# A decoder-layer kernel on eight cores: two edge tokens get a load of their own, and two loads swap places

## The chip, the cores and the metric

The kernel runs on the 8 cores of one Trainium2 chip. Each core has a TensorE (PE, matmuls), a VectorE (DVE), a ScalarE (ACT), a GpSimd (POOL) and a SyncE (SP) that here mostly issues DMAs; all of them read and write the core's own memory, and TensorE writes only into eight banks of PSUM (`ps`). The cores do not wait for each other in this program. The metric is the device time of one execution in microseconds (us), and the slowest core sets it.

## The reference, cut to what matters

The layer computes for 1,024 prompt tokens (and a few sample tokens) of width 1,024:

```python
xp = xp + 0.5 * swiglu_ffn(xp, ffn1_norm, ffn1_w_gate, ffn1_w_up, ffn1_w_down)
# ... latent attention + convolution, cross attention, then a second FFN
def swiglu_ffn(x, g, w_gate, w_up, w_down):
    h = rmsnorm(x, g)
    return (jax.nn.silu(h @ w_gate) * (h @ w_up)) @ w_down     # D_FF = 2816 = 22 chunks of 128
```

Everything is float32. The change touches only how the very first piece of this, `h @ w_gate` and `h @ w_up` for the first chunk of 128 hidden columns, gets going.

## The kernel before

Every core computes the first FFN for all 1,032 tokens (1,024 prompt tokens and 8 of its sample row). TensorE wants the model dimension on the partitions, so each tile of 128 tokens that arrives by DMA (`x_in`) is turned by eight 128x128 transposes on TensorE (`x_turned`, L1553) and copied from PSUM to `x_res` by VectorE (L2421). The 1,032 tokens are worked on in four **windows** of 258 (`QW`), q = 0 to 3. A window of 258 does not fit two tiles of 128: window 0 needs tiles 0 and 1 and the first two tokens (256 and 257) of tile 2.

Each float32 product is made of three matmuls, high x high, high x low, low x high (L820, L823, L824). For that ScalarE writes the rounded "high" half of each operand: `op_hi` for tokens, one instruction per window and per 128 model rows (L558, eight per window), and `home_hi` for weights (`plain_high`, L962). VectorE writes the "low" half `op_lo` (L563, eight per window) and GpSimd the low half of the weights, `home_lo` (L1226). A weight unit u holds half of the 128-column gate (u = 0, 1) or up (u = 2, 3) weights; `products(u, q)` is the twelve matmuls of unit u on window q. Those of unit u wait for that unit's low half (`unit_known`).

The order of work in the opening is written out by hand, for each engine separately:

- SP issues the loads: identity, one gain row, tiles 0 and 1, gate weights, tile 2, tiles 3 and 4 as one load of 1 MB, up weights, tile 5, the sample rows (called tile 8), tiles 6 and 7.
- TensorE turns tiles 0, 1, 2, then does `products(0,0)`, turns 3 and 4, does `products(1,0)`, turns 5, does `products(2,0)` and `products(3,0)`, turns 8 and 6, and goes on with window 1: `products(0,1)`, `products(1,1)`, tile 7, and so on. A tile's turn waits until the tile two places ahead of it has been copied out of the same PSUM banks (`X_AFTER`): tile 6 waits for the copy of tile 5.
- VectorE copies the tiles of a window (`X_OF_WINDOW`), then makes the eight lows of that window, then copies the tiles of the next. So the copy of tile 5 stands behind the lows of window 1.
- ScalarE takes the squares of tiles 0 and 1 (L572), the highs of gate units 0 and 1, waits for the copy of the last tile of window 0, makes its eight highs, then the highs of up units 2 and 3, the squares of tiles 2 and 3, the highs of window 1, the squares of tiles 4 and 5, the highs of window 2, and so on.

After the opening the kernel works through the remaining chunks, almost all of it matmuls.

Of the kernel before, what the change touches and what calls it, by code (L numbers as in the profile page):

```python
# [23 lines left out]
P = 128  # L24
CORES = 8
D_MODEL = 1024
# [11 lines left out]
CONV_DIM = 512  # L38
# [28 lines left out]
KC = D_MODEL // P  # L67
QT = SEQ // P
HW = T // 2
QW = T // 4  # L70
# [113 lines left out]
def hybrid_layer(nc, a, o):  # L184
    ctx = ExitStack()
    with ctx:
        limit = nc.sbuf_usable_end

        def at(name, shape, off, dt=F32):
            size = 4  # L190
            for s in shape[1:]:
                size *= s
            assert off % 4 == 0 and off + size <= limit, (name, off, size, limit)
            return nc.alloc_sbuf_tensor_at(name, shape, dt, offset=off)
# [13 lines left out]
        x_res = put("x_res", [P, KC, T])  # L208
# [7 lines left out]
        ident = put("ident", [P, P])[:, :]  # L216
# [9 lines left out]
        x_in_off = rest + 5 * 32 * HW  # L226
        x_in = at("x_in", [P, QT + 1, D_MODEL], x_in_off)
        vrows = at("vrows", [N_G, P], x_in_off + 4096 * (QT + 1))
        cwrows = at("cwrows", [CONV_WIDTH, CONV_DIM], x_in_off + 4096 * (QT + 1) + 512)
        ops_off = rest  # L230
        op_hi, op_lo, op_v = {}, {}, {}
        for n, name in enumerate(("A22", "A11", "S3", "A21", "A12", "S1", "S2")):
# [176 lines left out]
        ps = ctx.enter_context(nc.psum_tensor("ps", [P, 8, 512], F32))  # L409
        sems = {}  # L410

        def sem(name):
            if name not in sems:
                sems[name] = ctx.enter_context(nc.semaphore(name))
            return sems[name]
# [6 lines left out]
        x_parts = [sem("x_in%d" % n) for n in range(5)]  # L422
        x_landed = [sem("x_in5"), sem("x_in6")]
        xt_done, xt_dve = sem("xt_done"), sem("xt_dve")
        steps = Steps(nc.vector, sem("dve_chain"))
        def past(view, n):
            return view[0], view[1] + n
# [882 lines left out]
        X_TURNS = [0, 1, 2, 3, 4, 5, 8, 6, 7]  # L1310
        X_BANKS = {i: ((4, 5), (6, 7))[n % 2] for n, i in enumerate(X_TURNS)}
        X_AFTER = {i: X_TURNS[n - 2] for n, i in enumerate(X_TURNS) if n >= 2}
        X_OF_WINDOW = [(0, 1, 2), (3, 4), (5, 8, 6), (7,)]
        X_LOADS = [((0,), x_parts[0]), ((1,), x_parts[1]), ((2,), x_parts[2]), ((3, 4), x_parts[3]), ((5,), x_parts[4]), ((8,), x_landed[1]),
                   ((6, 7), x_landed[0])]

        def x_taken(i):
            return xt_dve, 2 * (X_TURNS.index(i) + 1)
# [105 lines left out]
        def _(sp):  # L1424
            sp.dma_start(ident, a["const"][:, C_IDENT:C_IDENT + P]).then_inc(const_in, 16)
            sp.dma_start(vrows[G_FFN1:G_FFN1 + 8, :], a["ffn1_norm"].rearrange("a (k p) -> (a k) p", p=P)).then_inc(const_in, 16)
            for n, (tiles, landed) in enumerate(X_LOADS):
                i = tiles[0]
                if i == QT:
                    sp.dma_start(x_in[0:NS, i, :], a["x_sample"]).then_inc(landed, 16)  # L1430
                else:
                    sp.dma_start(x_in[:, i:i + len(tiles), :],
                                 a["x_prompt"][0, i * P:(i + len(tiles)) * P, :].rearrange("(t p) d -> p t d", p=P)).then_inc(landed, 16)
                if n == 1:
                    ffn1.gate_load(sp, 0)
                elif n == 3:
                    ffn1.up_load(sp, 0)
            sp.dma_start(ones, a["const"][:, C_ONES:C_ONES + P]).then_inc(tables_in, 16)
            for n in range(HALF_PAGES):
# [104 lines left out]
        def _(pe):  # L1544
            def x_turned(i):
                c0, w = TOK[i]
                pe.wait_ge(*next((landed, 16) for tiles, landed in X_LOADS if i in tiles))
                if i in X_AFTER:
                    pe.wait_ge(*x_taken(X_AFTER[i]))
                for b, bank in enumerate(X_BANKS[i]):  # L1550
                    for k in range(4):
                        f0 = (4 * b + k) * P
                        mm = pe.transpose(ps[:, bank, k * P:k * P + w], x_in[0:w, i, f0:f0 + P], ident[0:w, 0:w])  # L1553
                    mm.then_inc(xt_done, 1)

            def first_row_turned():
                pe.transpose(ps[:, 0, 0:8], vrows[0:8, :], ident[0:8, 0:8]).then_inc(xt_done, 1)

# [9 lines left out]
            def opening():  # L1568
                def products(u, q, planes=range(KH), starts_unit=False):
                    ffn1.plain_products(pe, 0, u, q, None, planes, starts_unit)  # L1570
                pe.wait_ge(const_in, 16 * 2)
                first_row_turned()
                for i in range(3):
                    x_turned(i)
                pe.wait_ge(gains_in, 1)
                ffn1.unit_known(pe, 0, 0)
                products(0, 0, starts_unit=True)
                x_turned(3)
                x_turned(4)
                ffn1.unit_known(pe, 0, 1)  # L1580
                products(1, 0)
                x_turned(5)
                ffn1.unit_known(pe, 0, 3)
                products(2, 0)
                products(3, 0)
                x_turned(8)
                x_turned(6)
                products(0, 1)
                products(1, 1)
                x_turned(7)  # L1590
                products(2, 1)
                products(3, 1)
                pe.wait_ge(*x_taken(7))
                rows_turned()
                for q in (2, 3):
                    products(0, q)
                for q in (2, 3):
                    products(1, q, starts_unit=(q == 2))
                ffn1_n.spread(pe)
                pe.wait_ge(gains_in, 3)  # L1600
                for u in (2, 3):
                    for q in (2, 3):
                        products(u, q, starts_unit=(q == 2))
                pe.wait_ge(tables_in, 16)
# [548 lines left out]
        def _(act):  # L2153
# [10 lines left out]
            def first_opening():  # L2164
                ffn1_n.squares(act, 0)
                ffn1_n.squares(act, 1)
                ffn1.plain_high(act, 0, 0)
                ffn1.plain_high(act, 0, 1)
                for q in range(4):
                    act.wait_ge(*x_taken(X_OF_WINDOW[q][-1]))  # L2170
                    for k in range(KC):
                        ffn1_n.high(act, q, k)
                    if q == 0:
                        ffn1.plain_high(act, 0, 2)
                        ffn1.plain_high(act, 0, 3)
                    for i in ((2, 3), (4, 5), (8, 6, 7), ())[q]:
                        ffn1_n.squares(act, i)
                ffn1_n.spread_root(act)
                ffn1_n.factors(act)
                ffn1.plain_high(act, 1, 0)  # L2180
                ffn1.plain_high(act, 1, 1)
# [229 lines left out]
        def _(dve):  # L2411
# [4 lines left out]
            for q in range(4):  # L2416
                for n, i in enumerate(X_OF_WINDOW[q]):
                    c0, w = TOK[i]
                    for b, bank in enumerate(X_BANKS[i]):
                        dve.wait_ge(xt_done, 2 * X_TURNS.index(i) + b + 2)  # L2420
                        dve.tensor_copy(x_res[:, 4 * b:4 * b + 4, c0:c0 + w],  # L2421
                                        ps[:, bank, :].rearrange("p (k n) -> p k n", k=4)[:, :, 0:w]).then_inc(xt_dve, 1)
                if q == 0:
                    dve.wait_ge(gains_in, 1)
                for k in range(KC):
                    ffn1_n.low(dve, q, k)
# [371 lines left out]
```

## Time and profile before

| | us |
|---|---|
| median of 3 runs | 1118.79 |
| the runs | 1118.72, 1118.79, 1251.03 |
| the profiled execution | 1118.41 |
| its span, slowest core (core 2) | 1116.6 |
| spans of the 8 cores | 1111.6 to 1116.6 |
| TensorE busy | 1083.2 (97%) |
| VectorE, ScalarE, GpSimd busy | 593.1 (53%), 403.7 (36%), 525.2 (47%) |

The span is counted on one core from its first to its last instruction; the execution's time is 1.8 us more. A busy TensorE here is one that works through queued matmuls. Only in the first fortieth of the span is its busy share as low as 5 tenths; after that it stays at 8 or 9 tenths until the last slice, so what the opening costs is read in the first 30 us.

### The profile page before, as it was taken

To read this page: it belongs to the slowest core of one execution; us is meant where nothing else is said; L and a number is where in the kernel's file an instruction comes from. 1 tells how busy PE (TensorE), PEld (TensorE's weight loads), DVE (VectorE), ACT (ScalarE), POOL (GpSimd) and SP (SyncE) were. 2 spreads that over 40 slices of the span, in tenths; PEclk is the share of its full clock that TensorE was granted. 3 is DMA by queue.
4 is the path that set the end of the run, shared out by engine and by line. 5 is a ranking of instruction groups with operands and counts; after the bars stand their busy time and mean duration, and the time that the engine had idled before them with its cause. 6 is when DMAs were issued, how large, how long until landed. Compare 5 with 4: busy or idle time off the path is not lost.

```text
span 1116.6 us, 21464 instructions; the slowest of 8 cores (1111.6 to 1116.6 us)
## 1 busy us (share of the span) xinstructions
PE 1083.2 (97%) x8847; PEld 1049.0 (94%) x8847; DVE 593.1 (53%) x1328; ACT 403.7 (36%) x853; POOL 525.2 (47%) x386
## 2 busy tenths in 40 slices
PE   5999999999999999998999999999999999999997
PEld 5999999999999999998999999989878899899997
DVE  4685454535535444448788788971578712222202
ACT  5663333333333433334344434633543232220001
POOL 1167676876876867778788977720010000000000
PEclk9999999999999999998999999999999999999999
DMA  7111144153243333366654451438076257979970
GB/s 221 35 55 40 59 114 114 58 141 88 80 121 86 105 95 105 101 195 161 213 164 124 130 172 28 113 111 207 1 230 185 77 175 217 292 203 292 300 254 20
DMA packets 134867, 152.99 MB, mean 137 GB/s; under 512 B 4488, under 2 KB 113613, under 8 KB 133234
## 3 DMA queue, kind: packets, MB, share of 16 engines
q1 hardware_dynamic: 134177, 146.82, 45.3%
q0 software_dynamic: 448, 4.72, 1.4%
q8 instruction: 70, 1.15, 0.4%
q14 instruction: 26, 0.21, 0.1%
q10 hardware_dynamic: 146, 0.09, 0.0%
HBM read 131.12 MB, written 19.57 MB: 135 GB/s over the span
## 4 chain that ended last, share of the span: by engine, by line
PE 90%; DVE 3%; DMA 3%; ACT 1%; POOL 1%; issue 1%; SPq 0%; DVEq 0%; ACTq 0%; POOLq 0%
PE ps L865 12%; PE ps L860 12%; PE ps L864 12%; PE ps L2115 7%; PE ps L939 5%; PE ps L942 5%; PE ps L943 5%; PE ps L2131 4%; PE ps L1995 3%; PE ps L1762 3%; PE ps L1758 2%; PE ps L1668 2%; DMA f_raw<-in_ffn_w_up 2%; PE ps L1818 1%; PE ps L820 1%; PE ps L824 1%
## 5 line engine op out<-in xcount | busy, mean ns | idle before, releaser
L865 PE MATMUL ps<-op_hi_S,home_lo 128*128 128x258 f32 x640 | 181.3, 283 | 0.0
L860 PE MATMUL ps<-op_hi_S,home_hi 128*128 128x258 f32 x640 | 180.9, 283 | 0.3 <-ACT st_copy L1037 0.3
L864 PE MATMUL ps<-op_lo_S,home_hi 128*128 128x258 f32 x640 | 180.4, 282 | 0.0
L939 PE MATMUL ps<-g_hi,home_hi 128*128 128x258 f32 x560 | 159.7, 285 | 5.0 <-DVE x_res L1189 3.8
L942 PE MATMUL ps<-g_lo,home_hi 128*128 128x258 f32 x560 | 159.3, 284 | 0.0
L943 PE MATMUL ps<-g_hi,home_lo 128*128 128x258 f32 x560 | 159.0, 284 | 0.0
L1140 DVE TENSOR_TENSOR ps<-st_copy,ps 128x258 f32<-128x258 f32 x120 | 49.9, 429 | 189.5 <-PE ps L865 153.5
L865 PE MATMUL ps<-op_hi_A,home_lo 128*128 128x258 f32 x480 | 135.9, 283 | 0.0
L860 PE MATMUL ps<-op_hi_A,home_hi 128*128 128x258 f32 x480 | 135.7, 283 | 0.0
L864 PE MATMUL ps<-op_lo_A,home_hi 128*128 128x258 f32 x480 | 135.5, 282 | 0.0
L1210 POOL TENSOR_TENSOR home_lo<-home_v,home_hi 128x512 fp32r<-128x512 f32 x80 | 107.8, 1360 | 33.7 <-ACT home_hi L950 33.7
L860 PEld LDWEIGHTS ps<-op_hi_S,home_hi 128*128 128x128 f32 x640 | 120.9, 189 | 0.5 <-POOL home_lo L1210 0.5
L864 PEld LDWEIGHTS ps<-op_lo_S,home_hi 128*128 128x128 f32 x640 | 120.8, 189 | 0.0
L865 PEld LDWEIGHTS ps<-op_hi_S,home_lo 128*128 128x128 f32 x640 | 120.7, 189 | 0.0
L939 PEld LDWEIGHTS ps<-g_hi,home_hi 128*128 128x128 f32 x560 | 106.9, 191 | 5.4 <-DVE x_res L1189 4.0
L1189 DVE SCALAR_TENSOR_TENSOR x_res<-ps,x_res 128x258 f32<-128x258 f32 x280 | 103.3, 415 | 15.8 <-PE ps L943 15.3
L1210 POOL TENSOR_TENSOR home_lo<-f_raw,home_hi 128x512 fp32r<-128x512 f32 x60 | 77.6, 1308 | 71.0 <-ACT home_hi L950 71.0
L942 PEld LDWEIGHTS ps<-g_lo,home_hi 128*128 128x128 f32 x560 | 107.0, 191 | 0.0
L943 PEld LDWEIGHTS ps<-g_hi,home_lo 128*128 128x128 f32 x560 | 106.8, 191 | 0.0
L864 PEld LDWEIGHTS ps<-op_lo_A,home_hi 128*128 128x128 f32 x480 | 90.8, 189 | 0.0
L865 PEld LDWEIGHTS ps<-op_hi_A,home_lo 128*128 128x128 f32 x480 | 90.6, 189 | 0.0
L860 PEld LDWEIGHTS ps<-op_hi_A,home_hi 128*128 128x128 f32 x480 | 90.5, 189 | 0.0
(404 smaller groups left out, 2378.7 us busy)
## 6 DMA issues: line engine op xcount, KB each, us to landing
g_v<-g_keep SPq DMA_DIRECT2D x35, 516.0 KB, 4.5
g_keep<-st SPq DMA_DIRECT2D x10, 1290.0 KB, 7.5
f_raw<-in_ffn_w_gate SPq DMA_DIRECT2D x22, 512.0 KB, 5.5
f_raw<-in_ffn_w_up SPq DMA_DIRECT2D x22, 512.0 KB, 5.7
ring_b<-in_ffn_w_gate SPq DMA_DIRECT2D x11, 1024.0 KB, 8.5
ring_b<-in_ffn_w_up SPq DMA_DIRECT2D x11, 1024.0 KB, 10.3
ring_b<-in_ffn_w_down SPq DMA_DIRECT2D x11, 1024.0 KB, 7.8
f_raw<-in_ffn_w_down SPq DMA_DIRECT2D x12, 512.0 KB, 6.0
```

The costliest lines, as they stand in the source:

```text
L860: mm = pe.matmul(out, w, xhi[:, k, q], start=self.STARTS[unit] and k == 0, stop=False, skip_group_check=True)
L864: pe.matmul(out, w, xlo[:, k, q], start=False, stop=False, skip_group_check=True)
L865: mm = pe.matmul(out, lo, xhi[:, k, q], start=False, stop=self.STOPS[unit] and k == KH - 1, skip_group_check=True)
L939: mm = pe.matmul(out, whi, xhi, start=(p in self.SPAN_STARTS and i == 0), stop=False, skip_group_check=True)
L942: pe.matmul(out, whi, xlo, start=False, stop=False, skip_group_check=True)
L943: mm = pe.matmul(out, wlo, xhi, start=False, stop=(p in self.SPAN_STOPS and i == 1), skip_group_check=True)
L1140: dve.tensor_tensor(out, a, b, op).then_inc(self.evicted, 1)
L1189: dve.scalar_tensor_tensor(out=x, in0=ps[:, self.SPAN_BANKS[j], 0:QW], scalar=0.5, in1=x, op0=ALU.mult, op1=ALU.add).then_inc(self.added, 1)
L1210: pool.tensor_tensor(home_lo[unit][:, :], src[:, :], home_hi[unit][:, :].bitcast(F32), ALU.subtract).then_inc(self.low[0], 1)
L1762: mm = pe.matmul(ps[:, MEM_BANK[n], t * P:(t + 1) * P], mem_t[:, k, t * P:(t + 1) * P], slot[:, k * P:(k + 1) * P], start=(k == 0), stop=( ...
L2115: mm = pe.matmul(ps[:, bank, 0:W], ring2.slot(unit)[:, c0:c0 + P], hg[:, k, :], start=(k == 0), stop=(k == KC - 1))
L2131: mm = pe.matmul(ps[:, mb, 0:W], ring2.slot(unit)[:, c0:c0 + P], gated[:, c, :], start=(c == 0), stop=(c == FF_CHUNKS - 1))
```

## The change

Tokens 256 and 257 come a second time, by an 8 KB load of their own into `x_edge`, issued right after tile 1. They are turned by eight transposes of 2 rows (`edge_turned`) into PSUM bank 3 and copied into `x_res` by one VectorE copy. Window 0 then needs tiles 0 and 1 and this edge; tile 2 moves to window 1, and its copy leaves its first two tokens out. The up weights are loaded ahead of tiles 3 and 4. TensorE does `products(0,0)` after tiles 0, 1 and the edge; then tile 2, `products(1,0)`, `products(2,0)`, tiles 3 and 4, `products(3,0)`, tile 5, and from tile 8 on as before. ScalarE's highs of the two gate units move in between the highs of window 0.

```diff
-        X_OF_WINDOW = [(0, 1, 2), (3, 4), (5, 8, 6), (7,)]
+        X_OF_WINDOW = [(0, 1), (2, 3, 4), (5, 8, 6), (7,)]
+        X_FROM = {2: QW - 2 * P}
...
                 if n == 1:
+                    sp.dma_start(x_edge[:, :], a["x_prompt"][0, 2 * P:QW, :]).then_inc(edge_in, 16)
                     ffn1.gate_load(sp, 0)
-                elif n == 3:
+                elif n == 2:
                     ffn1.up_load(sp, 0)
...
+            def edge_turned():
+                w = QW - 2 * P
+                pe.wait_ge(edge_in, 16)
+                for k in range(KC):
+                    mm = pe.transpose(ps[:, 3, k * w:(k + 1) * w], x_edge[:, k * P:(k + 1) * P], ident[0:w, 0:w])
+                mm.then_inc(edge_pe, 1)
...
-                for i in range(3):
-                    x_turned(i)
+                x_turned(0)
+                x_turned(1)
+                edge_turned()
                 pe.wait_ge(gains_in, 1)
                 ffn1.unit_known(pe, 0, 0)
                 products(0, 0, starts_unit=True)
+                x_turned(2)
+                ffn1.unit_known(pe, 0, 1)
+                products(1, 0)
+                ffn1.unit_known(pe, 0, 2)
+                products(2, 0)
                 x_turned(3)
                 x_turned(4)
-                ffn1.unit_known(pe, 0, 1)
-                products(1, 0)
+                ffn1.unit_known(pe, 0, 3)
+                products(3, 0)
                 x_turned(5)
-                ffn1.unit_known(pe, 0, 3)
-                products(2, 0)
-                products(3, 0)
                 x_turned(8)
                 x_turned(6)
...
-                ffn1.plain_high(act, 0, 0)
-                ffn1.plain_high(act, 0, 1)
                 for q in range(4):
                     act.wait_ge(*x_taken(X_OF_WINDOW[q][-1]))
+                    if q == 0:
+                        act.wait_ge(edge_dve, 1)
                     for k in range(KC):
+                        if q == 0 and k in (2, 4):
+                            ffn1.plain_high(act, 0, k // 2 - 1)
                         ffn1_n.high(act, q, k)
...
                 if q == 0:
+                    dve.wait_ge(edge_pe, 1)
+                    dve.tensor_copy(x_res[:, :, 2 * P:QW], ps[:, 3, 0:KC * (QW - 2 * P)].rearrange("p (k n) -> p k n", k=KC)).then_inc(edge_dve, 1)
```

On SP's queue the loads of the opening stood like this before, from tiles 0 and 1 on (`in_x_prompt` is the prompt in memory; 128x2x1024 are two tiles at once):

```order
L1432 DMA x_in<-in_x_prompt 128x1024 x2
L718 DMA f_raw<-in_ffn_w_gate 128x8x128
L1432 DMA x_in<-in_x_prompt 128x1024
L1432 DMA x_in<-in_x_prompt 128x2x1024
L720 DMA f_raw<-in_ffn_w_up 128x8x128
```

And now:

```order
L1435 DMA x_in<-in_x_prompt 128x1024 x2
L1438 DMA x_edge<-in_x_prompt 2x1024
L720 DMA f_raw<-in_ffn_w_gate 128x8x128
L1435 DMA x_in<-in_x_prompt 128x1024
L722 DMA f_raw<-in_ffn_w_up 128x8x128
L1435 DMA x_in<-in_x_prompt 128x2x1024
```

The edge stands ahead of the gate weights, and the up weights now stand where tiles 3 and 4 stood.

On ScalarE, from the squares of tiles 0 and 1 (x_in) to the first highs of window 1, before (`home_hi` are weight highs, `op_hi` token highs):

```order
L572 ACTIVATE x_in,x_stats<-x_in 128x1024 x2
L962 ACTIVATE home_hi_95<-f_raw 128x512
L962 ACTIVATE home_hi_96<-f_raw 128x512
L558 ACTIVATE op_hi_A_70<-x_res,gains 128x258 x4
L558 ACTIVATE op_hi_A_79<-x_res,gains 128x258 x4
L962 ACTIVATE home_hi_97<-f_raw 128x512
```

And now:

```order
L574 ACTIVATE x_in,x_stats<-x_in 128x1024 x2
L560 ACTIVATE op_hi_A_71<-x_res,gains 128x258 x2
L964 ACTIVATE home_hi_96<-f_raw 128x512
L560 ACTIVATE op_hi_A_71<-x_res,gains 128x258 x2
L964 ACTIVATE home_hi_97<-f_raw 128x512
L560 ACTIVATE op_hi_A_80<-x_res,gains 128x258 x4
L964 ACTIVATE home_hi_98<-f_raw 128x512
```

The gate highs now stand behind two and four highs of window 0. What follows (second up high, squares of tiles 2 and 3, highs of window 1) keeps its order.

## Rows read from the trace of the kernel before

**Rows 1.** The page's head, and the spans of two cores.
```profile
span 1116.6 us, 21464 instructions; the slowest of 8 cores (1111.6 to 1116.6 us)
core 2: 1116.6 us, clock 0.994
core 7: 1115.3 us, clock 0.992
```

**Rows 2.** Chain of waits, core 2, first 60 us: start, duration (us), what.
```profile
2.47 0.44 SPq L718
2.95 0.60 SPq L1432
3.59 1.08 SPq L1432
4.71 16.78 DMA f_raw<-in_ffn_w_up
...
22.57 1.94 ACT x_in L572 x3
...
25.18 3.31 DVE op_lo_A L563 x8
28.49 1.31 DVE x_res L2421 x3
29.84 1.06 PE ps L1553 x8
```

**Rows 3.** Who waited for whom, TensorE, core 2, 22 to 60 us: total, times, longest.
```profile
PE ps L1553 <- DVE x_res L2421: 0.8, 1, 0.8
```

**Rows 4.** DMA issues, core 2: size, us to landing; gate, tile 2, tiles 3+4.
```profile
f_raw<-in_ffn_w_gate SPq DMA_DIRECT2D x1, 512.0 KB, 9.9
x_in<-in_x_prompt SPq DMA_DIRECT2D x1, 512.0 KB, 11.3
x_in<-in_x_prompt SPq DMA_DIRECT2D x1, 1024.0 KB, 14.2
```

**Rows 5.** Timeline, TensorE, core 2: start, length, instruction, idle before it and its releaser.
```profile
6.71 3.83 PE L1553 MATMUL ps<-ident,x_in 128*128 128x128 f32 x16 [3.63 <-DMA x_in<-in_x_prompt]
14.33 1.97 PE L1553 MATMUL ps<-ident,x_in 128*128 128x128 f32 x8 [3.79 <-DMA x_in<-in_x_prompt]
18.32 0.55 PE L820 MATMUL ps<-op_hi_A,home_hi 128*128 128x258 f32 x1 [2.03 <-DVE op_lo_A L563]
...
21.04 2.19 PE L1553 MATMUL ps<-ident,x_in 128*128 128x128 f32 x16
22.98 0.37 PE L820 MATMUL ps<-op_hi_A,home_hi 128*128 128x258 f32 x1
...
24.52 1.04 PE L1553 MATMUL ps<-ident,x_in 128*128 128x128 f32 x8
```

**Rows 6.** Timeline, ScalarE, core 2.
```profile
10.64 1.06 ACT L572 ACTIVATE x_in<-x_in 128x1024 f32<-128x1024 f32 x1 [0.68 <-PE ps L1553]
...
21.52 1.15 ACT L962 ACTIVATE home_hi<-f_raw 128x512 fp32r<-128x512 f32 x2 [1.14 <-DMA f_raw<-in_ffn_w_up]
...
24.65 3.32 ACT L558 ACTIVATE op_hi_A<-x_res,gains 128x258 fp32r<-128x258 f32 x8
```

**Rows 7.** Timeline, VectorE, core 2: copies of tiles 3 and 4, of tile 6.
```profile
21.95 2.48 DVE L2421 COPY x_res<-ps 128x512 f32<-128x512 f32 x4 [0.99 <-PE ps L1553]
...
30.50 1.29 DVE L2421 COPY x_res<-ps 128x512 f32<-128x512 f32 x2 [0.62 <-PE ps L1553]
```

**Rows 8.** Timeline, GpSimd, core 2: weight lows.
```profile
13.12 2.49 POOL L1226 TENSOR_TENSOR home_lo<-f_raw,home_hi 128x512 fp32r<-128x512 f32 x2 [12.28 <-ACT home_hi L962]
```

**Rows 9.** ScalarE's timeline and the chain of waits, core 7: tile 1's squares; window 1's first high.
```profile
11.63 1.06 ACT L572 ACTIVATE x_in<-x_in 128x1024 f32<-128x1024 f32 x1 [0.53 <-PE ps L1553]
```
```profile
24.16 0.52 ACT op_hi_A L558
```

**Rows 10.** Stretches, TensorE, core 7: length, PE busy (instructions), granted clock, DMA share, GB/s.
```profile
21.00:22.00 1.00, 1.00 (x7) 0.50 0.94 379
22.00:23.00 1.00, 1.00 (x10) 0.78 0.50 126
```

More of the change, by code:

```diff
@@ L229, in hybrid_layer @@
         cwrows = at("cwrows", [CONV_WIDTH, CONV_DIM], x_in_off + 4096 * (QT + 1) + 512)
+        x_edge = at("x_edge", [QW - 2 * P, D_MODEL], x_in_off + 4096 * (QT + 1) + 512 + 4 * CONV_DIM)
         ops_off = rest
@@ L424, in hybrid_layer @@
         xt_done, xt_dve = sem("xt_done"), sem("xt_dve")
+        edge_in, edge_pe, edge_dve = sem("edge_in"), sem("edge_turned"), sem("edge_taken")
         steps = Steps(nc.vector, sem("dve_chain"))
@@ L2418, in _ @@
                     c0, w = TOK[i]
+                    w0 = X_FROM.get(i, 0)
                     for b, bank in enumerate(X_BANKS[i]):
                         dve.wait_ge(xt_done, 2 * X_TURNS.index(i) + b + 2)
-                        dve.tensor_copy(x_res[:, 4 * b:4 * b + 4, c0:c0 + w],
-                                        ps[:, bank, :].rearrange("p (k n) -> p k n", k=4)[:, :, 0:w]).then_inc(xt_dve, 1)
+                        dve.tensor_copy(x_res[:, 4 * b:4 * b + 4, c0 + w0:c0 + w],
+                                        ps[:, bank, :].rearrange("p (k n) -> p k n", k=4)[:, :, w0:w]).then_inc(xt_dve, 1)
                 if q == 0:
+                    dve.wait_ge(edge_pe, 1)
+                    dve.tensor_copy(x_res[:, :, 2 * P:QW], ps[:, 3, 0:KC * (QW - 2 * P)].rearrange("p (k n) -> p k n", k=KC)).then_inc(edge_dve, 1)
                     dve.wait_ge(gains_in, 1)
```

## The prediction

> **What bounds the kernel now.** I read the spans first. The cores do not wait for each other, core 2 is slowest with 1116.6 us, and core 7 is 1.3 us behind it [rows 1]. The profiled execution took 1118.41 us, 0.38 under the median of 1118.79; the sums below are in the span, and 2.2 us (1118.79 - 1116.6) turn a span into a predicted median.
>
> Next the waits of TensorE. From 22 to 60 us it waits once, 0.8 us, for a copy out of PSUM [rows 3]. So from the turn of tile 6 at 29.84 on, TensorE runs through, and the whole rest of the program moves with that one start.
>
> The chain of waits tells what sets it [rows 2]: the load of the up weights, issued at 4.71, lands at 21.49; ScalarE makes the two up highs at 21.52 and the squares of tiles 2 and 3 [rows 2, 6]; the highs of window 1 start at 24.65 [rows 6]; VectorE's eight lows follow; behind them in its order stands the copy of tile 5, and for that the turn of tile 6 waits. From the start of window 1's highs to the turn of tile 6 is 29.84 - 24.65 = 5.19 us, and nothing in it is edited. I call that start H. **The end of the kernel moves as H moves.** The first product's start is not on this chain at all: it is at 18.32 [rows 5], and TensorE idles 0.8 us later on anyway.
>
> **The change, part by part (core 2).**
>
> *The loads.* Issue start plus time to landing gives [rows 2, 4]: gate 2.47 + 9.9 = 12.4, tile 2 2.95 + 11.3 = 14.3, tiles 3 and 4 3.59 + 14.2 = 17.8, up 21.5. They land in the order of issue, 3.5 us for 1 MB of tokens and 3.7 for 512 KB of weights. Swapped, up lands at about 14.3 + 3.7 = 18.0, and tiles 3 and 4 land where up landed, 21.5. The edge adds 8 KB of the 5 MB; bounds: nothing, or 0.5 us on everything behind it (two rows of 4 KB, if one DMA engine carries both: a 512 KB tile is 128 rows, 8 for each of the 16 engines, and tile 2 landed 1.9 us behind the gate weights, so 0.24 each). I take 0.2: tiles 3 and 4 at 21.7. The Trainium skill (DMA: Bandwidth & Descriptors, "Why a DMA increments its semaphore by 16 and not by 1") has such a load spread over as many engines as divide its two partitions, that is two; by it one row lies on each of two engines, and the sum would be the same.
>
> *The first product.* The turns of tiles 0 and 1 end at 10.54 [rows 5]. Eight small transposes and a small copy are not in the trace at this clock; between nothing and one tile's price (1.97 and 0.7), I take 0.8 and 0.3, nearest to their size, so ScalarE may start window 0's highs at about 11.7; its squares of tile 1 end at 11.8 anyway [rows 6], which hides the edge. Two highs take 2 x 0.415 (3.32 / 8), then a gate high 0.57 [rows 6]: 13.2, with the gate weights there since 12.4. GpSimd's low takes 1.25 and a step of 0.1 [rows 8]: `products(0,0)` starts at 14.6 instead of 18.32. **3.7 us earlier.**
>
> *TensorE up to tiles 3 and 4.* Twelve matmuls took 21.04 - 18.32 = 2.72 at the 1.2 GHz level and 24.52 - 22.98 = 1.54 at 2.4 GHz; eight transposes 1.97 and 1.04 [rows 5]. What stood ahead of tiles 3 and 4 was one unit's products; now it is three and the turn of tile 2: 14.6 + 2.7 + (1.0 or 2.0) + 3.1 = 21.4 to 22.4. The up high is ready in time: up lands at 18.0, high and low take 0.57 + 0.1 + 1.25, 19.9, and `products(2,0)` comes at 19.9 to 20.9. So the turn of tiles 3 and 4 starts at 21.7 (the load) to 22.4 (TensorE), where it started at 21.04.
>
> *H.* Before, ScalarE was last. Now its up highs are done by 19.2 and it waits for the copy of tile 4. That is 1.95 us after a tile's turn starts (29.84 to 31.79 for tile 6) plus two more copies, 1.24: 3.2 us [rows 5, 7]. The squares of tile 3 need the turn of tile 3, 1.0, and 1.1, and lie beside it. So H = 21.7 + 3.2 = 24.9 to 22.4 + 3.2 = 25.6, against 24.65: **+0.25 to +0.95, I take +0.5**. The gain of 3.7 us at the first product goes into a longer wait of TensorE for the copy of tile 5 (some 3 us instead of 0.8). What was late by the up weights is now late by tiles 3 and 4, which land at the same moment and have the longer way to H.
>
> *The rest.* Tile 2's copy moves out of window 0's path to behind window 0's lows, where VectorE waits; its tile comes well before tile 3's. Bank 3 is next used in window 1. Tile 5, issued last but two in either order, was turned at 24.52 without a wait and is now wanted near 26. All nothing, and if tile 2's copy were late, tile 4's turn, which reuses its banks, would be: 0.6 us at most.
>
> **The other cores.** A core on which up came earlier relative to TensorE loses more. Core 7: its squares of tile 1 end at 12.8 [rows 9], so 12.8 + 0.83 + 0.57 + 1.35 = 15.5, + 2.7 + (1.0 or 2.0) + 3.1 = 22.3 to 23.3, + 3.2 = 25.5 to 26.5, against 24.16 [rows 9]: +1.4 to +2.3. Its span would be 1116.7 to 1117.6, core 2's 1116.85 to 1117.55. Middle: both near 1117.1, so the slowest core moves from 1116.6 to 1117.1, and the median to **1119.3**.
>
> **Rivals.**
>
> 1. *TensorE's clock rises later against its work* (slower). Core 7's clock is at 0.50 of 2.4 GHz, the lower level (1.2 GHz), until 22 us, and on core 2 the products at 18.32 ran at that level and those at 22.98 at the upper one [rows 5, 10]. The new stream starts with 24 matmuls more ahead of tiles 3 and 4, and if the level changes only where it did before, about 21 to 22 us, then of those behind tile 2's turn (19.3 on core 2) eight run at 0.215 and sixteen at 0.125: H at 19.3 + 1.7 + 2.0 + 3.2 = 26.2, +1.55 on core 2, 1118.2, 1120.4 in the median. In full, with no rise before tile 4's turn, it is 14.6 + 2.7 + 2.0 + 5.4 + 3.8 + 0.7 = 29.2, +4.5, 1123.3. For it: work that starts sooner after a pause. Against it: on core 2 it had risen some 3 us after the first product. The Trainium skill (TensorE: Matmul & The Clock Gate, "Part 1: The HAM clock gate") says that the gate's observation is not tied to the kernel's start, so that the turn varies from run to run; by that rule both outcomes of this paragraph can occur.
> 2. *TensorE and the loads are both quicker than I count* (faster). If tiles 3 and 4 did not land later than 17.8 for the swap, or all loads come sooner, TensorE alone binds. Its floor is the gate landing at 12.4 + 0.57 + 1.35 = 14.3, + 2.6 + 1.0 + 3.0 = 20.9, H = 24.1: -0.55, 1118.2. It decides once tiles 3 and 4 land before 21.4. Against it: four landings in issue order [rows 2, 4]. Even this keeps a seventh of the 3.7 us.
> 3. *The 3.7 us reach the end.* That needs H not to set the rest. 1115.1. Against it stands the chain itself.
> 4. *The edge doesn't come early.* The small load lands behind the gate weights, at 12.4, and not while tiles 0 and 1 are being turned. With 0.8 and 0.3 behind it the first highs start at 13.5, everything of TensorE comes 1.7 later, 23.1 to 24.1, and H at 26.3 to 27.3; 1120.4 to 1121.4. For it speaks only that a small load has a fixed cost; against it, that loads land in issue order.
>
> **How the numbers follow.** Forecast (1118.9 to 1119.8, with the landings' own scatter 1118.6 to 1120.0): 0.60. Rival 1: 0.15; rival 2: 0.13; rival 3: 0.03; rival 4: 0.09. The range takes in the forecast, rival 2's 1118.2 and the middles of rivals 1 and 4: **1117.8 to 1121.2**; outside are the fully late clock, rival 3 and the tail of 4. Two per cent is 22 us, about what a measurement of this kernel can tell from no change; no case comes near it. Faster 0.01, within 0.98, slower 0.01.
>
> **What would show it.** Right: first L820 product near 14.6 on core 2; up landing near 18, tiles 3 and 4 near 21.6; window 1's highs released by VectorE's copy of tile 4, near 25; TensorE's wait for the copy of tile 5 grown from 0.8 to about 3 us; the turn of tile 6 near 30.3. Wrong: that turn before 29.5, or a wait past 30 us that is not in the trace now.

## The result, and the profile after

The changed kernel took 1122.67 us (median of 9 runs, from 1120.16) against 1118.79 (9 runs beside it). The ratio is 1.0029, with a 95% interval of 1.002 to 1.0039: **slower by 3.2 us** (2.2 to 4.4). Some executions of either kernel run slower as a whole, with a lower granted clock on a die, and the ratios leave them out while the medians take them in, which is why 3.2 is less than the difference of the two medians, 3.9. I had said 1119.3 and a range up to 1121.2; the time lies outside it. Run again beside the experiments, against 1118.58, it took 1121.17: 1.0024 (1.0014 to 1.0033). That is less than 2% in either case, but a difference that the measurement tells.

The head of the page, and the spans of six cores, answer to [rows 1]:

```profile
span 1121.4 us, 21484 instructions; the slowest of 8 cores (1114.4 to 1121.4 us)
PE 1087.3 (97%) x8855; PEld 1052.6 (94%) x8855; DVE 595.3 (53%) x1329; ACT 404.5 (36%) x853; POOL 524.6 (47%) x386
core 1: 1118.7 us, clock 0.993
core 2: 1114.9 us, clock 0.993
core 3: 1120.6 us, clock 0.992
core 4: 1121.4 us, clock 0.990
core 5: 1118.5 us, clock 0.993
core 7: 1120.3 us, clock 0.992
```

TensorE is busy 4 us longer (1087.3 against 1083.2, each on the slowest core), though it has only eight 2-row transposes more. Core 2, on which the sum was worked out, is now among the quick ones; core 4 is the slowest. On both, TensorE's waits from 22 to 60 us answer to [rows 3]: still one wait, for the same copy, but 3.5 us instead of 0.8.

```profile
PE ps L1557 <- DVE x_res L2438: 3.5, 1, 3.5
```

TensorE's timeline on core 4, answering to [rows 5] (start, length, instruction, idle before it and what released it; L1557 is a tile's turn, L1564 the edge's, L822 a first product):

```profile
10.73 0.66 PE L1564 MATMUL ps<-ident,x_edge 2*128 2x2 f32 x8
14.81 0.55 PE L822 MATMUL ps<-op_hi_A,home_hi 128*128 128x258 f32 x1 [3.42 <-POOL home_lo L1228]
...
17.53 1.91 PE L1557 MATMUL ps<-ident,x_in 128*128 128x128 f32 x8
...
22.88 1.91 PE L1557 MATMUL ps<-ident,x_in 128*128 128x128 f32 x16
...
26.09 1.63 PE L1557 MATMUL ps<-ident,x_in 128*128 128x128 f32 x16
31.23 1.94 PE L1557 MATMUL ps<-ident,x_in 128*128 128x128 f32 x8 [3.51 <-DVE x_res L2438]
...
36.58 1.04 PE L1557 MATMUL ps<-ident,x_in 128*128 128x128 f32 x8
```

The last two rows are the turns of tiles 6 and 7. The same eight transposes took 1.06 us in [rows 2] and take 1.94 here. And from the start of one turn to the next, between which stand the same 24 matmuls, it is 36.58 - 31.23 = 5.35 us; in the kernel before it is 3.77 or 3.78 on every core. The stretches around it, core 4 (columns as in [rows 10], with VectorE, ScalarE and GpSimd behind TensorE's two), say why:

```profile
29.00:31.00 2.00, 0.00 (x0) 0.00 (x0) 2.00 (x6) 2.00 (x4) 0.00 (x0) 1.00 0.05 15
31.00:32.00 1.00, 0.78 (x4) 0.81 (x5) 0.27 (x3) 0.44 (x2) 0.00 (x0) 0.59 0.00 0
32.00:34.00 2.00, 2.00 (x11) 2.00 (x10) 1.39 (x2) 0.07 (x1) 0.00 (x0) 0.50 0.00 0
34.00:35.00 1.00, 1.00 (x8) 1.00 (x7) 0.53 (x2) 1.00 (x3) 0.00 (x0) 0.71 0.00 0
35.00:37.00 2.00, 2.00 (x19) 2.00 (x18) 2.00 (x6) 2.00 (x6) 0.00 (x0) 1.00 0.02 4
```

The granted clock still reads 1.00 of 2.4 GHz in the pause (29 to 31); after 3.5 us without a matmul, TensorE goes on at 0.50, the 1.2 GHz level, and is back at 1.00 by 35. On the eight cores the lower level lasts 2.8 to 5.8 us from the start of tile 6's turn. In the two microseconds at 0.50 it got 11 matmuls done, at 1.00 it gets 19. The Trainium skill (TensorE: Matmul & The Clock Gate, "HAM oscillation — how this bites in real kernels") describes this: a wait ahead of a burst of matmuls lets the clock fall, and the burst starts at half speed. The trace agrees.

ScalarE's timeline on core 4, answering to [rows 6] (L964 the up highs, L574 the squares, L560 window 1's highs, whose start is H):

```profile
18.65 1.15 ACT L964 ACTIVATE home_hi<-f_raw 128x512 fp32r<-128x512 f32 x2 [2.35 <-DMA f_raw<-in_ffn_w_up]
...
24.02 1.06 ACT L574 ACTIVATE x_in<-x_in 128x1024 f32<-128x1024 f32 x1 [3.18 <-PE ps L1557]
...
26.04 3.32 ACT L560 ACTIVATE op_hi_A<-x_res,gains 128x258 fp32r<-128x258 f32 x8 [0.87 <-DVE x_res L2438]
```

H is now released by VectorE's copy of tile 4, and on core 4 it is at 26.04, where the kernel before had it at 23.94. Tile 6's turn starts 31.23 - 26.04 = 5.19 behind it, to the hundredth the distance of before. No core's turn of tile 3 waited for its load: on core 4 tiles 3 and 4 landed at 4.73 + 17.3 = 22.0 and were turned from 22.88, on core 2 at 4.57 + 16.3 = 20.9 and from 21.25. TensorE, busy since the first product, reached them last.

One execution of one core scatters by more than the effect, so I read four landmarks on all 8 cores of each profiled execution and took their means (us): the first product, H, the turn of tile 6 to the turn of tile 7, and the first matmul of `ffn1_n.spread`, which stands behind all products of the opening. "Pause" is TensorE's wait ahead of tile 6.

| kernel | first product | H | pause | tile 6 to 7 | spread | mean span |
|---|---|---|---|---|---|---|
| before | 17.23 | 24.13 | 0.3 to 1.3 | 3.77 or 3.78 | 43.28 | 1114.46 |
| after | 14.96 | 25.72 | 3.5 | 5.1 to 6.5 | 46.91 | 1117.91 |
| after, second time | 14.86 | 25.44 | 3.5 | 5.3 to 6.5 | 46.86 | 1117.31 |

The 3.63 us that the spread is late are 1.59 of H and 2.04 between tile 6's turn and the spread. The expectations below name one more landmark, the first down product (the first matmul with the down weights): it is at 74.73 in the mean before, and at 78.36 and 78.31 after, so 31 us later the whole lateness still stands. The mean span is 3.45 longer, 2.85 in the second execution: as forecast, little or nothing behind the opening gives it back.

### The profile page after: what moved, and what is told of

The parts are those of the page before. It is cut to its first block, busy times and chain, and to the rows that moved or that the text cites. A ratio compares the mean times of both kernels' runs of the same rounds, so it can differ in the third digit from the quotient of the medians.

```text
span 1121.4 us, 21484 instructions; the slowest of 8 cores (1114.4 to 1121.4 us)
## 1 busy us (share of the span) xinstructions
PE 1087.3 (97%) x8855; PEld 1052.6 (94%) x8855; DVE 595.3 (53%) x1329; ACT 404.5 (36%) x853; POOL 524.6 (47%) x386
## 4 chain that ended last, share of the span: by engine, by line
PE 88%; DVE 4%; DMA 3%; POOL 2%; ACT 2%; issue 1%; SPq 0%; DVEq 0%; ACTq 0%; POOLq 0%
PE ps L867 12%; PE ps L862 12%; PE ps L866 12%; PE ps L2129 7%; PE ps L941 5%; PE ps L945 4%; PE ps L944 4%; PE ps L2009 4%; PE ps L2145 4%; PE ps L1776 3%; PE ps L1772 2%; PE ps L822 1%; PE ps L825 1%; PE ps L826 1%; DMA span_raw<-in_ffn_w_down 1%; PE ps L1682 1%
```

## The experiments

Two theories. **Clock**: 2 of the 3.6 us are matmuls at the 1.2 GHz level behind the long pause, and 1.6 are H, late because tiles 3 and 4 are turned behind three units' products and tile 2 instead of one unit's products. **Late only** (the rival): the pause itself costs nothing, as I had predicted; all of it is the later tiles 3 and 4, whether by TensorE's order or by the loads.

### Fill the pause

The changed kernel, with 24 transposes of the identity into bank 3, which nothing reads, between tiles 8 and 6:

```diff
                 x_turned(8)
+                pe.wait_ge(edge_dve, 1)
+                for n in range(24):
+                    pe.transpose(ps[:, 3, 0:P], ident, ident)
                 x_turned(6)
```

> The changed kernel, with 24 transposes of the identity into the then idle PSUM bank 3 between the turn of tile 8 and the turn of tile 6, where TensorE waits 3.5 us for the copy of tile 5. They compute nothing that is used. Theory 1 (the pause lets TensorE's clock fall to 1.2 GHz, and window 1's products then run at it): the turn of tile 6 stays where it is against the start of window 1's highs, tile 7's turn comes 3.8 us behind tile 6's, as before the change, and not 5.1 to 6.5; the mean over the cores of the first down product falls from 78.4 by about 2.0 us to 76.4, the time by about 2 us to some 1120. Theory 2 (the pause is harmless, the products behind it are slow through waits for the lows or through missing records): nothing moves, 1121 to 1123.

Measured: 1.0009 (0.9999 to 1.0019), 1119.46 against 1118.54. H 25.32, pause 0.75, tile 6 to 7 **3.77 or 3.78 on every core**, spread 44.48, first down product 75.93. TensorE on core 4, the fill (L1603) and the turns of tiles 6 and 7, and two of the stretches from before:

```profile
26.68 2.84 PE L1603 MATMUL ps<-ident 128*128 128x128 f32 x24
30.27 1.06 PE L1557 MATMUL ps<-ident,x_in 128*128 128x128 f32 x8 [0.75 <-DVE x_res L2441]
...
34.05 1.03 PE L1557 MATMUL ps<-ident,x_in 128*128 128x128 f32 x8
```
```profile
31.00:32.00 1.00, 1.00 (x11) 1.00 (x9) 1.00 (x2) 0.00 (x0) 0.00 (x0) 1.00 0.00 0
32.00:34.00 2.00, 2.00 (x19) 2.00 (x18) 1.42 (x4) 1.74 (x5) 0.00 (x0) 1.00 0.00 0
```

Work that nothing needs, put into idle time, takes the kernel from 1.0029 or 1.0024 to 1.0009, each against the kernel before on the same chip. The intervals of 1.0029 and 1.0009 just miss each other and those of 1.0024 and 1.0009 overlap, so the landmarks have to carry the argument: the spread comes 2.4 earlier, 0.4 of which is H's scatter, and the row from 32 to 34 has the granted clock at 1.00 with 19 matmuls where it had 0.50 with 11. This is what tells the theories apart: "late only" has nothing to gain here. What is left over before, 44.48 - 43.28 = 1.2, is H's own lateness in this execution (25.32 - 24.13).

### Tiles 3 and 4 ahead of unit 2

```diff
                 products(1, 0)
-                ffn1.unit_known(pe, 0, 2)
-                products(2, 0)
                 x_turned(3)
                 x_turned(4)
+                ffn1.unit_known(pe, 0, 2)
+                products(2, 0)
                 ffn1.unit_known(pe, 0, 3)
```

> The changed kernel, but TensorE turns tiles 3 and 4 ahead of the products of unit 2 and not behind them; loads and the edge are as in the change. Theory 1 (the start of window 1's highs, H, is set by TensorE's being late for tiles 3 and 4, and the clock falls in the pause that this leaves): H falls by 0.5 to 1.5 us in the mean of the cores (25.7 now), down to what the landing of tiles 3 and 4 allows; the wait ahead of tile 6's turn shrinks to 1 to 2 us and the clock stays up; together 2.5 to 3.5 us less at the first down product (78.4 now), the time 1118.5 to 1120. Theory 2 (the late landing of tiles 3 and 4 sets H alone): H stays at 25.7 within 0.3, the pause shrinks all the same, gain 2 us at most.

Measured: 1.0017 (1.0007 to 1.0027), 1120.33; spread 44.86, first down product 76.31. H falls by 1.1 to 24.65, so TensorE's order, and not the loads, had held tiles 3 and 4 back; now their turn waits for the load on five of the eight cores. But I had expected the shorter pause, 2.1 us, to keep the clock, and that missed: cores 0 and 4 did tile 6 to 7 in 3.78, the other six in 5.06 to 5.35. Core 5, TensorE's turns of tiles 6 and 7, then stretches:

```profile
30.24 1.06 PE L1557 MATMUL ps<-ident,x_in 128*128 128x128 f32 x8 [2.10 <-DVE x_res L2438]
35.53 1.03 PE L1557 MATMUL ps<-ident,x_in 128*128 128x128 f32 x8
```
```profile
30.00:32.00 2.00, 1.76 (x14) 1.79 (x15) 1.39 (x5) 0.45 (x2) 0.00 (x0) 0.88 0.00 1
32.00:34.00 2.00, 2.00 (x11) 2.00 (x11) 1.42 (x5) 1.77 (x5) 0.00 (x0) 0.50 0.00 0
```

The turn behind the pause is still at full speed (1.06), and the clock falls a little later, while matmuls run without a gap. So it is on four of the six cores, and there the burst does not start slow, other than on core 4 of the changed kernel. Who looks only at the first instruction behind a pause does not see the loss. The time and the first down product came out 0.3 and 0.4 above the ends of what I had expected (1120 and 75.9).

### The swap of the loads alone

The kernel before, with the up weights loaded ahead of tiles 3 and 4 and nothing else:

```diff
                     ffn1.gate_load(sp, 0)
-                elif n == 3:
+                elif n == 2:
                     ffn1.up_load(sp, 0)
```

> The kernel before with one part of the change: the up weights are loaded ahead of tiles 3 and 4. No edge load, no reordering. Theory 1: tiles 3 and 4 land where up landed (20 to 21.5 us), H comes 3.2 to 3.9 us behind that, some 0.3 to 1.0 us later than before (24.1 in the mean), TensorE has no long pause ahead of tile 6, the clock stays up, the first down product comes 0.3 to 1.0 later than 74.75, the time is 1119 to 1120. Theory 2 (the loads' order is what costs the 3 us): first down product past 77, 1121 or more.

Measured: 1.0011 (1.0001 to 1.0021), 1119.71; H 24.88 (+0.75), pause up to 0.65, spread 44.10 (+0.8), first down product 75.55. As expected: the swap takes something for itself, because tiles 3 and 4 now land last and TensorE waits for them on seven of eight cores (1.68 us on core 4, TensorE's timeline):

```profile
21.32 1.97 PE L1553 MATMUL ps<-ident,x_in 128*128 128x128 f32 x16 [1.68 <-DMA x_in<-in_x_prompt]
```

### The edge without the swap, tiles first

The changed kernel with the loads in the old order, tiles 2, 3 and 4 turned ahead of unit 1's products and tile 5 ahead of unit 2's, and ScalarE's squares of tiles 2 and 3 ahead of the up highs:

```diff
-                elif n == 2:
+                elif n == 3:
                     ffn1.up_load(sp, 0)
...
                 x_turned(2)
+                x_turned(3)
+                x_turned(4)
                 ffn1.unit_known(pe, 0, 1)
                 products(1, 0)
+                x_turned(5)
                 ffn1.unit_known(pe, 0, 2)
                 products(2, 0)
-                x_turned(3)
-                x_turned(4)
                 ffn1.unit_known(pe, 0, 3)
                 products(3, 0)
-                x_turned(5)
                 x_turned(8)
...
+                    for i in ((2, 3), (4, 5), (8, 6, 7), ())[q]:
+                        ffn1_n.squares(act, i)
                     if q == 0:
                         ffn1.plain_high(act, 0, 2)
                         ffn1.plain_high(act, 0, 3)
-                    for i in ((2, 3), (4, 5), (8, 6, 7), ())[q]:
-                        ffn1_n.squares(act, i)
```

> The change's edge load and edge turn, but with the loads of before (tiles 3 and 4 ahead of up); TensorE turns tiles 2, 3, 4 right behind the first product, then does unit 1, tile 5, units 2 and 3, tile 8, tile 6; ScalarE takes the squares of tiles 2 and 3 ahead of the up highs. If H decides: tiles 3 and 4 land at 17 to 18, TensorE turns them from about 18.5, the up highs end at 22 to 22.8, so H is 22.3 to 23.3 in the mean against 24.1 before the change and 25.7 after it; the pause ahead of tile 6 is about 1 us, the clock stays up; the first down product comes 0.8 to 1.8 us ahead of 74.75, the time is 1117 to 1118. If the first product's start, and not H, decided, it would be level with the changed kernel, 1121 to 1123, since that start is the same in both.

Measured: 0.9998 (0.9972 to 1.0025), 1119.44; the interval is wide, and the median is 0.9 over the 1118.54 beside it. H comes at 22.57, 1.56 ahead of the kernel before, as expected, and yet the spread at 44.21 and the first down product at 75.66 are 0.9 behind it, where I had expected the latter 0.8 to 1.8 ahead. Two things eat it. The clock: the pause is 1.66 us and seven of eight cores lose the level (tile 6 to 7 5.28 to 5.37; core 1 3.80). And the way from H to tile 6's turn is 6.4 instead of 5.19. The second was new to me. VectorE's eight lows, core 4, in this kernel's twin with a fill (`f_early_fill2`, below), and GpSimd's up-weight lows in the same execution:

```profile
22.87 4.53 DVE L565 SCALAR_TENSOR_TENSOR op_lo_A<-x_res,gains,op_hi_A 128x258 fp32r<-128x258 f32 x8 [0.65 <-ACT op_hi_A L560]
```
```profile
21.99 2.73 POOL L1228 TENSOR_TENSOR home_lo<-f_raw,home_hi 128x512 fp32r<-128x512 f32 x2 [6.25 <-ACT home_hi L964]
```

The eight lows took 3.31 in [rows 2]. H has moved so far forward that it meets GpSimd's work on the up weights, which stood ahead of it before. Narrowed to the start of this stretch, the first two lows alone take 2.14 us, where two of eight in 3.31 are 0.83:

```profile
22.87 2.14 DVE L565 SCALAR_TENSOR_TENSOR op_lo_A<-x_res,gains,op_hi_A 128x258 fp32r<-128x258 f32 x2 [0.65 <-ACT op_hi_A L560]
```

The 1.3 too many are about one GpSimd instruction of this form (2.73 / 2 = 1.37). The Trainium skill (SBUF — State Buffer, "Who interferes with whom") says that a VectorE instruction with two SBUF inputs contends with a GpSimd instruction that reads SBUF, and calls the contention an exclusive lock in which the order of issue decides who waits. The size of the loss agrees with that, and the lows of window 2 in the same execution, with GpSimd idle, take 3.30 again; no run here takes the GpSimd work away from window 1's to prove it.

### The fills again, with the new orders

Four more kernels put fills into these versions: `a_fill_both` is the first fill and 12 transposes more ahead of the first product; `b_order_fill` has 15 of them ahead of tile 6 in the second experiment's order; `f_early_fill` has 12 in the last one's; `f_early_both` has both of these 12. The lines are those of the first diff, with another count, and for the one ahead of the first product:

```diff
                 edge_turned()
+                pe.wait_ge(edge_dve, 1)
+                for n in range(12):
+                    pe.transpose(ps[:, 3, 0:P], ident, ident)
                 pe.wait_ge(gains_in, 1)
```

> The changed kernel with both of TensorE's long pauses filled by transposes of the identity that nothing uses: 24 ahead of tile 6, as in a_fill, and 12 between the edge's turn and the first product. Theory 1 (H, the start of window 1's highs, was set by TensorE's late arrival at tiles 3 and 4, and two thirds of that is the first product and tile 2 at 1.2 GHz): the clock is up at or soon behind the first product, the turn of tiles 3 and 4 then starts where they land, 21 to 22 us, H is 24.6 to 25.0 in the mean against 25.3 in a_fill, first down product 75.2 to 75.6 against 75.9, time 1118.5 to 1119.5. Theory 2 (the landing sets H already, the clock at the start costs nothing): H and the down product as in a_fill within 0.2 of tiles 3 and 4's landing.

> b_order (tiles 3 and 4 turned ahead of unit 2's products), with 15 unused transposes in the pause of 2.1 us ahead of tile 6. Theory 1 (the pause drops the clock in most cores): tile 7's turn comes 3.8 us behind tile 6's on every core, against 5.1 to 5.3 on seven of them in b_order; the first down product falls by 1.3 to 1.5 us, from 76.3 to about 74.9, level with the kernel before; time 1118.3 to 1119.3, same as before. Theory 2: no change from b_order, 1120.

> f_early, with 12 unused transposes in the pause of 1.7 us ahead of tile 6. Theory 1: the clock stays up, tile 7 follows tile 6 by 3.8 us on every core; tile 6's turn stays at H + 6.4, because VectorE's lows of window 1 take 4.5 us beside GpSimd's weight lows and 3.3 without; the first down product falls by some 1.3 us, from 75.7 to about 74.3, ahead of the kernel before (74.75); time 1117.5 to 1118.5. Theory 2: as f_early.

> f_early_fill with 12 more unused transposes between the edge's turn and the first product. The clock rises earlier and tiles 3 and 4 are copied sooner, but H then waits for the up weights' landing (21 to 21.7) and the two up highs, so H falls only where TensorE set it, by 0 to 0.5 us in the mean (22.6 in f_early); first down product 73.8 to 74.3; time 1117.3 to 1118.3. If it falls by 1 us or more against f_early_fill, the first stretch at 1.2 GHz costs the end more than H tells.

These four ran on a chip that granted TensorE only some 0.89 of its clock over the whole program (the kernel before: 1196.23 us there), so their times say little of ours; in the first 45 us the clock was at its usual levels, and I read those alone. From 45 to 75 us it was already lower (0.87 to 0.96 on core 4 of `a_fill_both` and `f_early_fill`), so their first down products, 75.57 to 76.96, can't be held against the expectations.

| kernel | ratio (95%) | H | pause | tile 6 to 7, mean | spread |
|---|---|---|---|---|---|
| a_fill_both | 1.0006 (0.9989 to 1.0023) | 24.86 | 0.75 | 3.78 | 44.02 |
| b_order_fill | 1.0011 (0.9998 to 1.0023) | 24.93 | 0.3 | 3.78 | 44.10 |
| f_early_fill | 0.9996 (0.9983 to 1.001) | 22.40 | 0.2 | 3.78 | 42.75 |
| f_early_both | 0.9997 (0.9973 to 1.0022) | 22.48 | 0.2 | 3.78 | 42.79 |

With a fill no core of any of them lost the clock ahead of window 1, and each spread is H + 19.1 to 20.4, by H's distance to tile 6 alone. The fill ahead of the first product did bring the clock up earlier. Of the first unit's twelve matmuls at most five ran at the lower level in `a_fill_both`, where in `a_fill` all twelve did, and tile 2's turn took 1.03 or 1.04 us on every core, against 1.18 to 1.91 (in `f_early_both` one core of eight missed the early rise). But it moved H by little that I can tell from scatter: 24.86 and 22.48 against 25.32 and 22.40 without it. TensorE then waits further on, for GpSimd's lows of the up weights ahead of unit 2's products, up to 2.0 us on five of the eight cores. Core 0 of `a_fill_both`, tile 2's turn and the first product of unit 2:

```profile
16.14 1.04 PE L1557 MATMUL ps<-ident,x_in 128*128 128x128 f32 x8
...
20.57 0.39 PE L822 MATMUL ps<-op_hi_A,home_hi 128*128 128x258 f32 x1 [1.94 <-POOL home_lo L1228]
```

H is 24.65 to 24.93 in `b_order`, `b_order_fill`, `d_swap` and `a_fill_both`, by whatever way TensorE is in time for the swapped loads, and 25.32 to 25.72 in the four executions in which it turns them behind unit 2 with the low clock at the start (`after` twice, `a_fill`, and `g1_useful` below). So of the 1.59 in H about 0.75 is the swap, and the rest, up to 0.8, TensorE's late arrival, of which the low clock at the start is a part.

### The best of them, and useful work in place of a fill

On a chip with the usual clock (before: 1118.58) I ran the changed kernel again (its figures are above), `f_early_fill` again, and two kernels that put real products ahead of tile 6's turn. The first, on the changed kernel:

```diff
                 x_turned(8)
-                x_turned(6)
                 products(0, 1)
                 products(1, 1)
+                x_turned(6)
                 x_turned(7)
...
                     products(0, q)
-                for q in (2, 3):
-                    products(1, q, starts_unit=(q == 2))
+                    products(1, q, starts_unit=(q == 3))
```

The second is the "edge without the swap" kernel with `products(0, 1)` alone ahead of `x_turned(6)`, and the same change on windows 2 and 3.

> The changed kernel once more, as the yardstick on the chip of the three others. All theories: about 3 us over the kernel before; H 25 to 26.5 in the mean of the cores, a pause of 3.5 us ahead of tile 6, the clock down after it on every core, first down product 78 to 79.

> f_early_fill once more, since its first run met a chip whose clock was low all through the kernel. Theory 1: first down product about 74.2 in the mean (74.75 before the change), time 0 to 1 us under the kernel before. If it is over the kernel before, what the pause costs is not only the clock.

> The changed kernel, with work in its long pause in place of unused transposes: the products of units 0 and 1 on window 1 ahead of tile 6's turn, not behind it (2.9 us of matmuls that wait only for window 1's lows); on windows 2 and 3 unit 1 follows unit 0 window by window. Theory 1: tile 6's turn stays at H + 5.2, the clock stays up, and TensorE has 3 us less to do behind it. Then ScalarE's and VectorE's chain binds (tile 6's turn to the last low of window 3: 12.1 us; the spread of the norm factors 0.5 behind that, against 14.0 before): the spread comes at H + 17.8, 43.0 to 43.8 in the mean against 43.3 before the change and 46.9 after it; first down product 74.5 to 75.3; time level with the kernel before within 1 us. Theory 2 (the pause costs only its clock): 2 us under the changed kernel, as a_fill.

> f_early with one of these products, unit 0 on window 1, ahead of tile 6's turn, and the same order on windows 2 and 3. Tile 6's turn at 28.5 to 29.2 as in f_early, the clock up, the spread 12.6 to 12.9 behind it, 41.3 to 42.0 in the mean, 1.3 to 2.0 ahead of the kernel before; first down product 72.8 to 73.5 against 74.75; time 1 to 2 us under the kernel before. If only the clock mattered, it would be level with f_early_fill.

| kernel | median | ratio (95%) | H | pause | spread | mean span |
|---|---|---|---|---|---|---|
| after2 | 1121.17 | 1.0024 (1.0014 to 1.0033) | 25.44 | 3.5 | 46.86 | 1117.31 |
| f_early_fill2 | 1117.89 | 0.9993 (0.9983 to 1.0003) | 22.57 | 0.2 | 42.92 | 1113.36 |
| g1_useful | 1120.80 | 1.0016 (1.0006 to 1.0025) | 25.65 | 0.45 | 45.52 | 1115.96 |
| g2_useful | 1118.35 | 0.9991 (0.9982 to 1.0001) | 22.81 | none | 42.79 | 1114.00 |

The first down products are at 78.31, 74.37, 76.97 and 74.24. The first two kernels came out as expected. Both useful versions missed what I expected (43.0 to 43.8, and 41.3 to 42.0, for the spread; 74.5 to 75.3, and 72.8 to 73.5, for the first down product). The products kept TensorE busy ahead of tile 6, but what had been a wait there came back further on: the turn of the parameter rows (L1573) now waits for the copy of tile 7, since tiles 6 and 7 are turned later against it than before. In `g2_useful` that wait is 0.9 us and no core loses the clock; in `g1_useful` it is 2.4 us, and on five of the eight cores the clock falls behind it. Core 2, TensorE's timeline and stretches:

```profile
30.16 1.94 PE L1557 MATMUL ps<-ident,x_in 128*128 128x128 f32 x16 [0.44 <-DVE x_res L2437]
...
37.33 0.34 PE L1573 MATMUL ps<-ident,vrows 65*128 65x65 f32 x1 [2.36 <-DVE x_res L2437]
```
```profile
36.00:38.00 2.00, 0.67 (x5) 0.58 (x5) 1.19 (x2) 2.00 (x5) 0.00 (x0) 0.73 0.00 0
38.00:40.00 2.00, 2.00 (x11) 1.94 (x10) 0.98 (x3) 2.00 (x6) 0.00 (x0) 0.50 0.00 0
40.00:42.00 2.00, 2.00 (x12) 2.00 (x11) 2.00 (x6) 1.99 (x6) 0.00 (x0) 0.50 0.03 8
```

No version is faster than the kernel before by more than its interval. The best two are 0.8 and 1.0 us ahead by the ratio, with intervals that just take in 1. What the edge's load buys in the end is at most that, and it needs the loads in the old order and something that keeps TensorE busy.

## Why the prediction was wrong

**The step that failed** is the sentence "The gain of 3.7 us at the first product goes into a longer wait of TensorE for the copy of tile 5 (some 3 us instead of 0.8)". The wait is there, where I put it and of that size (3.5 us), but I costed it at nothing beyond H, on the premise "The end of the kernel moves as H moves". It costs the clock behind it: 2.04 us between tile 6's turn and the spread, in the mean of the cores. The fill took that away and the time followed. Of the 3.63 us this is the larger half.

**The second miss is the size of H.** +0.5 on core 2, and "both near 1117.1" as the middle; the mean over the cores is +1.59. I had the loads or TensorE as what comes last for tiles 3 and 4, and took a value near the loads; it was TensorE on all eight cores. The forecast worked out two cores. On core 7 it said 25.5 to 26.5 and 26.39 was measured. On core 2 it said 24.9 to 25.6 and 24.41 was measured: tiles 3 and 4 landed at 20.9 and were turned at 21.25, not from 21.7 on. Cores 1, 3 and 5, which I had not worked out, have H at 26.9 to 27.1. There the first product is late (15.3 to 16.2), or the clock rises later against the work: on core 4 the rows of 20 of the first 36 matmuls of the products are over 0.3 us long (0.28 is the length at the upper level), where on every core of the kernel before 13 of the first 24 are, twelve at the lower level and one behind a turn. A median of slowest cores is set by those, not by the core that was slowest in one execution.

Step by step otherwise:

- *The loads.* Up at 18.65 on core 4 (forecast for core 2 18.0, there 17.46); tiles 3 and 4 at 22.0 on core 4 and 20.9 on core 2 (forecast 21.7). Right within 0.8. The swap alone costs 0.8 of the 1.6 in H.
- *The first product.* 14.44 on core 2, forecast 14.6; 14.81 on core 4. Right. Of the edge: eight transposes 0.66 on core 4 and 1.01 on core 2, a copy 0.17, against 0.8 and 0.3.
- *From the turn of tiles 3 and 4 to H* 3.2: 26.04 - 22.88 = 3.16 on core 4, 24.41 - 21.25 = 3.16 on core 2. Right. *H to tile 6* 5.19: right.
- *Nothing behind it gives time back.* Right in the mean within 0.8: spread +3.63 and +3.58, spans +3.45 and +2.85.
- *Rival 1* had TensorE's clock as its mechanism, but rising late at the start, around 21 us. That happened on five cores in part (15 to 20 matmuls instead of 13), some tenths of a microsecond each, and the fill ahead of the first product, which removed it, took at most 0.5 off H. The larger loss was the same clock at a place that no rival named, ten microseconds later, and with 0.15 I had given the clock too little.
- *Rival 2* has its sign on core 2, where tiles 3 and 4 landed before 21.4, TensorE alone bound and H fell by 0.24; in the mean H rose, so it does not explain the result. *Rival 4* fell: the edge was turned right behind tile 1, at 10.73 on core 4. *Rival 3* fell with the result.
- *The kernel before.* "Before, ScalarE was last" holds on five cores; on cores 0, 1 and 7 VectorE's copy of tile 4 already released H.

The rows for it stood in the trace of before. I took the slow products at 18.32 in [rows 5] for a clock that had not yet risen, which fits core 2, where tile 2's turn took 1.97 us as well. On cores 3, 5 and 7 it had risen and fallen again: tile 2's turn took 1.10 us there, and behind the next pause, 2.19 us, the first product ran at the lower level. Core 7 of the kernel before, TensorE's timeline and two stretches:

```profile
14.26 1.10 PE L1553 MATMUL ps<-ident,x_in 128*128 128x128 f32 x8 [2.73 <-DMA x_in<-in_x_prompt]
17.54 0.56 PE L820 MATMUL ps<-op_hi_A,home_hi 128*128 128x258 f32 x1 [2.19 <-DVE op_lo_A L563]
```
```profile
14.00:15.00 1.00, 0.74 (x7) 0.75 (x8) 0.04 (x1) 0.00 (x0) 1.00 (x2) 1.00 1.04 308
16.00:17.00 1.00, 0.00 (x0) 0.00 (x0) 0.34 (x2) 0.72 (x2) 0.00 (x0) 0.50 1.02 313
```

I did not ask what a pause of 3 us would do once the clock had risen, and these rows held the answer.

## What to carry to other kernels

Slack on TensorE is not free: before calling a longer wait of it hidden, price what follows at the lower clock level (here 0.215 us a matmul instead of 0.125, for 2.8 to 5.8 us, a loss of 2 us in the mean), and look for a wait that is already in the program and is about to grow. An earlier start in front of a fixed bound only lengthens the pause at that bound. And a wait that is filled by moving real work may come back at the next place that reuses a buffer, so follow the tile's whole round before counting a gain.

## What the runs showed of the hardware that I had not expected

- Pauses and the clock, over the cores of the profiled executions: up to 1.3 us ahead of tile 6 (before) none lost the level; at 1.66 seven of eight, at 2.1 six of eight, at 2.4 (`g1_useful`, further on) five of eight, at 3.5 all sixteen. With a fill ahead of tile 6, none of 48. It is not the pause's length alone, since one core kept it at 1.69 and two at 2.1. I had expected 2.1 to be harmless.
- The fall may come with the first matmul behind the pause (1.94 us for eight transposes at 3.5 us of pause on core 4) or 0.8 to 1.4 us into the work that follows (1.06 for the same eight at 2.1).
- VectorE's lows of a window take 3.30 us by themselves and 4.53 beside GpSimd's lows, whose own pair goes from 2.49 [rows 8] to 2.73.
